# Two fused transformer blocks on one core: the order of the constant loads, of the modulation weight loads and of level 0 of the recurrence

## The edit

Four places are changed. SyncE lets fewer modulation loads go with units 6 and 7 (17 and 20 in place of 19 and 24), and from unit 8 on it counts one unit further back. GpSimd issues the loads of the three constants first, no longer behind the first unit's weights (`landed[0]`), and clears K and Q after them. VectorE's `level_keep(0)` stands at s = 10 in place of s = 11. TensorE's `level(0)` stands after half unit 9 in place of 10; the other levels stay where they were.

```diff
-ADA_LOAD = {3: 7, 4: 11, 5: 14, 6: 19, 7: 24}
+ADA_LOAD = {3: 7, 4: 11, 5: 14, 6: 17, 7: 20}
@@ SyncE
                     if 3 <= g < 16:
-                        load_ada(ADA_LOAD[g] if g in ADA_LOAD else min(ADA_DONE[g - 4] + ADA_RING, ADA_LATE))
+                        load_ada(ADA_LOAD[g] if g in ADA_LOAD else min(ADA_DONE[g - 5] + ADA_RING, ADA_LATE))
@@ GpSimd
             g.memset(ones[:, :], 1.0).then_inc(x_in, 16)
 
-            for n in ("K0", "K1", "Q0", "Q1"):
-                seq.mark(g.memset(flat(S[n]), 0.0))
-            pool.wait_ge(landed[0], 16)
             g.dma_start(ident[:, :], ident_d).then_inc(const_in, 16)
             g.dma_start(S["alibi"], alibi_d).then_inc(const_in, 16)
             g.dma_start(S["masks"], masks_d).then_inc(const_in, 16)
+            for n in ("K0", "K1", "Q0", "Q1"):
+                seq.mark(g.memset(flat(S[n]), 0.0))
             seq.wait()
@@ VectorE
-                if s == 11:
-                    level_keep(0)
                 if half and s < 22:
                     level_diff((s - 7) // 2)
-                if half == 0 and 12 <= s <= 24:
+                if half == 0 and 10 <= s <= 24:
                     level_keep((s - 10) // 2)
@@ TensorE
-                if s == 10:
-                    level(0)
-                if s % 2 and 11 <= s <= 23:
+                if s % 2 and s <= 23:
                     level((s - 9) // 2)
```

## The program it belongs to

```python
proj = xn @ w_in[layer]                  # 14 units of 256 columns
q_a, k_a, v_a, q_r, f_r, i_r, g_r = jnp.split(proj, IN_SPLITS, axis=-1)
attn = moba_attention(q_a, k_a, v_a)     # causal, with an alibi bias
rec = hgrn2(q_r, f_r, i_r, g_r, lb, rec_norm_g)
h = h + jnp.concatenate([attn, rec], axis=-1) @ w_out[layer]

# in hgrn2:
cum = jnp.cumsum(logf)
decay = jnp.where(causal, jnp.exp(cum_t - cum_s), 0.0)
scores = jnp.einsum('bhtd,bhtsd,bhsd->bhts', q, decay, k)
o = scores @ v + (q * jnp.exp(cum)) @ state

# second network, each of two layers: c (1024), ada_w (1024 x 6144)
m = jax.nn.silu(c) @ ada_w + ada_b
```

## Baseline

| | |
|---|---|
| time, median of 3 runs | 1649.17 us (1648.81 to 1652.34) |
| the profiled execution: time, span | 1652.34 us, 1650.5 us |
| TensorE busy | 1402.6 us (85%) |
| VectorE busy | 1027.7 us (62%) |
| GpSimd busy | 591.1 us (36%) |
| ScalarE busy | 492.5 us (30%) |
| mean granted TensorE clock | 0.952 |
| DMA | 454.10 MB, mean 275 GB/s over the span; 378, 325, 198 and 253 GB/s in the first four of 40 slices |
| chain that ended last, by engine | TensorE 49%, VectorE 15%, GpSimd 11%, DMA 10%, issue 10% |

### Its profile

One profiled execution on the slowest core, in us unless ns is written; L12 is line 12 of the kernel. 1 busy time (PEld: TensorE's weight loads), 2 busy tenths in 40 slices (PEclk: granted clock), 3 DMA queues, 4 the chain that ended last, 5 costly groups with the idle time before them and its releaser, 6 DMA issues.

```text
span 1650.5 us, 20006 instructions
## 1 busy us (share of the span) xinstructions
PE 1402.6 (85%) x7372; PEld 1033.0 (63%) x7372; DVE 1027.7 (62%) x1832; ACT 492.5 (30%) x827; POOL 591.1 (36%) x630
## 2 busy tenths in 40 slices
PE   7999986877777777687777789799999998989998
PEld 6888876422222222332222269799999996889998
DVE  5995679747465565665654456678887437554544
ACT  2232102111111211121221126343444556444342
POOL 1420155566666666566676610012221002100000
PEclk9999997899999999799999999999999998999999
DMA  9957498899999999999999964669995341244450
GB/s 378 325 198 253 170 392 295 337 376 345 369 370 372 368 357 371 350 348 375 368 361 367 371 270 162 256 217 319 322 316 174 135 151 77 77 149 173 177 189 25
DMA packets 113930, 454.10 MB, mean 275 GB/s; under 512 B 12032, under 2 KB 29584, under 8 KB 100544
## 3 DMA queue, kind: packets, MB, share of 16 engines
q0 software_dynamic: 81616, 297.84, 47.8%
q1 hardware_dynamic: 32240, 155.31, 26.0%
HBM read 452.06 MB, written 1.05 MB: 275 GB/s over the span
## 4 chain that ended last, share of the span: by engine, by line
PE 49%; DVE 15%; POOL 11%; DMA 10%; issue 10%; ACT 2%; another core or an unknown queue 2%; POOLq 0%; DVEq 0%; SPq 0%
PE psum L2025 14%; POOL arena L497 11%; DMA arena<-v_d,arena 8%; PE psum L2039 8%; PE psum L1686 7%; DVE arena L1274 5%; PE psum L1933 5%; PE psum L1669 3%; PE psum L1656 3%; PE psum L1699 1%; DMA arena<-u_d,arena 1%; DVE wlo L956 1%; PE psum L1723 1%; PE psum L1653 1%
## 5 line engine op out<-in xcount | busy, mean ns | idle before, releaser
L1933 PE MATMUL psum<-arena 128*128 128x512 f32 x952 | 489.2, 645 | 172.3 <-DMA arena<-v_d,arena 127.1
L1933 PEld LDWEIGHTS psum<-arena 128*128 128x128 f32 x952 | 172.6, 199 | 486.7 <-DMA arena<-v_d,arena 293.0
L1274 DVE CUSTOM_DVE_ANT_0 arena<-arena,psum 128x1024 f32<-128x1024 f32 x256 | 305.3, 1219 | 205.4 <-DMA arena<-u_d,arena 162.6
L497 POOL DMA_INDIRECT arena<-u_d,arena x256 | 244.1, 954 | 202.1 <-issue 64.6
L497 POOL DMA_INDIRECT arena<-v_d,arena x256 | 243.7, 952 | 82.8 <-issue 74.9
L956 DVE TENSOR_TENSOR wlo<-ring,whi 128x2048 fp32r<-128x2048 f32 x74 | 169.5, 2291 | 107.8 <-ACT whi L565 107.8
L699 ACT ACTIVATE arena<-ident,arena 128x128 f32<-128x128 f32 x238 | 84.0, 394 | 439.4 <-PE psum L1933 230.9
L2025 PE MATMUL psum<-xh,whi 128*128 128x256 f32 x704 | 201.2, 286 | 9.3 <-DVE xl L950 5.6
L2025 PE MATMUL psum<-xl,whi 128*128 128x256 f32 x704 | 200.5, 285 | 0.0
L2025 PE MATMUL psum<-xh,wlo 128*128 128x256 f32 x704 | 200.4, 285 | 0.0
L565 ACT ACTIVATE whi<-ring 128x2048 fp32r<-128x2048 f32 x74 | 140.7, 1901 | 27.9 <-PE psum L1686 23.4
(11 more groups left out here) (287 smaller groups left out, 2273.7 us busy)
## 6 DMA issues: line engine op xcount, KB each, us to landing
ring<-w_ffn SPq DMA_DIRECT2D x44, 1536.0 KB, 6.4
second<-w_ada POOLq DMA_DIRECT2D x64, 384.0 KB, 6.3
arena<-w_ada SPq DMA_DIRECT2D x50, 384.0 KB, 7.4
ring<-w_inproj SPq DMA_DIRECT2D x14, 1024.0 KB, 9.1
ring<-w_qkv SPq DMA_DIRECT2D x12, 1024.0 KB, 5.1
ring<-w_l0in SPq DMA_DIRECT2D x10, 1024.0 KB, 4.9
ring<-w_peerq SPq DMA_DIRECT2D x8, 1024.0 KB, 5.3
sq<-w_ada SPq DMA_DIRECT2D x14, 384.0 KB, 6.7
```

The costliest lines, as they stand in the source:

```text
L497: g.indirect_dma_start(S["rows"][:, p % GRING, :], None, u_d if kind == "u" else v_d, bass.IndirectOffsetOnAxis(S["idx"][:, n // SLOTS, n ...
L1274: v.tensor_tensor_reduce(row, row, xrow[n // SLOTS], 1.0, 0.0, ALU.mult, ALU.add, S["act"][:, n // SLOTS, n % SLOTS:n % SLOTS + 1]).then_i ...
L1933: ins = t.matmul(vacc[tt][:, at], S["diag"][:, c % DIAGS, :], row[:, at], start=(n % SLOTS == 0), stop=(n == LAST_PE[tt]))
```

## Forecast, written ahead of the run

The prediction took TensorE as the bound in the first 80 us, where the change acts. Start 3.5, level 0 1.9 and modulation weights 1.5 summed to +7 us, giving 1656 us, range 1649 to 1662.

## Measured

The kernel now needs 0.85% more time.

The kernel with the change takes 1664.49 us in the median (1662.99 to 1667.91), beside 1650.29 us before in the same measurement (1648.81 to 1652.34): the ratio is 1.0085, with a 95% interval of 1.0066 to 1.0102. It is slower by about 14 us. A loss given in us beside a ratio is the ratio applied to the time before; the two medians can lie up to 2.1 us away from that.

The account below looks back on a forecast made before the run.

Parts of the forecast that it names:

- Slower, and carried through: TensorE, gapless from 64 to 156 us, carries nearly every microsecond of level 1's later start; slower given 0.70.
- The start: First projection unit: constant loads issued at about 1 us get 1.2 to 1.5 MB ahead of its weights; +3.5 us.
- Level 0 one half unit earlier: TensorE's wait before level 0 grows from 1.95 to 5.4 us, the one before level 1 goes; +1.9 us.
- The modulation weights: Later-issued loads put VectorE's masked copies 0.5 to 1 us behind TensorE's 8.9 us period, three times; +1.5 us.
- The way to a faster kernel: Constants barely disturb first weights, lighter loading spares VectorE 2.5 us of early DMA waits; about 1645 us, chance 0.12.

## Looking back

### Why the direction was right and the size was not

**The main cause of the measured outcome** is the modulation loads of unit 8 and later, counted one unit further back. In this stage TensorE does one unit of the input projection and one level of the recurrence in turn, and VectorE copies each level's scores under a mask (the masked copy) and does the modulation's multiply-adds between. VectorE now stands before multiply-adds whose weights have only just been issued (7.41 us in the longest wait, where there was no such wait from 55 to 100 us before), and behind them in its order are copies for which TensorE waits. With the loads changed alone the kernel was 0.54% slower (8.9 us), with only the count from unit 8 on changed 0.44% (7.3 us), of 0.85% (14 us) for the whole change. In the traces of these two and of the whole change, TensorE lost 7.8 to 7.9 us between levels 2 and 4 each time. With the whole change kept and VectorE's operations moved behind the landings, the kernel was 0.37% slower, so 8 us came back.

**The parts add up.** Alone, the loads cost 0.54%, the constants 0.17% and level 0 0.16%: 0.87% together, 0.85% measured (by the medians 6.8, 3.2 and 2.9 us, 12.9 of 14.2). Each of the small two has an interval that reaches to zero or nearly so (0.01% to 0.33% and 0.00% to 0.31%), but the traces show both: 3.7 us and about 2.4 us of delay of TensorE.

**Slower, and carried through: right.** The prediction said that a later start of the recurrence's levels is carried on because TensorE runs without a gap afterwards. Level 4 was 13.34 us late and the last sum of the second norm, 92 us further on, 13.36 us late.

**The start, forecast at +3.5 us: right in mechanism and size.** The constants now load beside the first unit's weights. The first matmul waited for these weights until 12.61 us; before it began at 8.72, so that is 3.9 us. The input itself was not delayed (VectorE began at 6.24 us, before 6.15); what the constants pushed back was the weights behind it. 3.9 us at the 418 GB/s of the stretch from 8.7 to 12.6 us are 1.6 MB, where 1.2 to 1.5 were assumed. In the whole kernel's profile only 2.6 us of them were left at unit 1, because unit 0 ran in 8.78 us instead of 10.07; with the constants moved alone it didn't, and 3.8 were left. That is luck of the execution. How much of the 3.9 us a launch loses depends on it: with only the counts of units 6 and 7 changed, unit 1 began 1.37 us earlier than before and level 0 still 0.33 us later; VectorE had waited 6.5 us for modulation weights by then, so the quick unit 0 gained nothing there.

**Level 0 one half unit earlier, forecast at +1.9 us: right.** The wait before it, for a product of GpSimd, became 5.29 us (5.4 was forecast), the wait of 1.55 us before level 1 went, and TensorE lost 1.65 us between the two levels in the profile after, 2.0 us where level 0 was moved alone.

**The modulation weights, forecast at three times 0.5 us = +1.5 us: the step that failed.** The forecast was that in each of three units the masked copy, behind multiply-adds whose weights land late, comes 0.5 to 1 us late. The term was named with its mechanism and the right operations, but it measured 9.2 us between levels 1 and 4 in the trace, six times as much. Four things were mis-sized:

1. The overshoot of one period. The prediction's own figures do not give 0.5 to 1 us: 7.4 us to landing, two or three operations of 1.03 us and 1.34 us of copies are 10.8 to 11.8 us, and less the 8.9 us period that is 1.9 to 2.9 us, or 5.7 to 8.8 us in three. With these the sum would have been 11 to 14 us. Measured, from unit 6's end to the end of the second masked copy, the chain is: issue and landing about 6.1 us (weights of the unit issued at 75.37, the operation starts at 81.51), three operations at 2.13 for one and 2.14 for two, 4.3 us in all, then the copy of the unit's result, 0.68 us, which stands ahead of the masked copy and was left out, then 1.31 us. That is 12.4 us. TensorE's period was 8.7 us in the trace before (levels 2 and 3 began at 71.10 and 79.80), and the waits before level 2 and level 3, 1.33 and 2.26 us, make up 3.6 of the 3.7 us between.
2. The copy of unit 7's result was late as well, and the first attention scores wait for it: 1.98 us. The prediction watched only the masked copies.
3. TensorE's clock. The waits before level 2, level 3 and the first scores, 1.33, 2.26 and 1.98 us, sum to 5.6 us. Another 1.58 us went into level 3 (3.53 us for 1.95) and 1.67 us into the half unit behind the scores (5.39 for 3.72), where the granted clock was 0.54 and 0.69. The rows of the kernel before had shown one such stretch, a half unit of 5.31 us behind a wait of 1.95, and the prediction left further ones out of its sum. The Trainium skill, "TensorE: Matmul & The Clock Gate", in the section "Part 1: The HAM clock gate (the "warmup" mystery)", says that how busy the engine has been recently sets its clock to one of two rates; these two stretches agree, as each follows a wait, but not every such wait was followed by a slow stretch (2.02 us for level 3's matmuls behind a wait of 2.75 us, with only the count from unit 8 on changed).
4. What is lost doesn't recover. Each late unit end delays the next issue of loads, since SyncE issues them on that end. The delay grew by 1.43, 2.49 and 5.28 us from level to level. From unit 8 on the program has two operations in a unit where it had five, and VectorE had no wait for modulation weights from 91.7 to 107.6 us; two later ones, of 1.68 us before 109.36 and 4.16 us before 160.34, added nothing to the delay.

5.6 + 3.25 = 8.8 of the 9.2 us are waits and slow matmuls so named. Most of the other 0.4 us lies at the waits too: without one, a level begins 0.16 us before the modelled end of the unit ahead of it (64.19 + 7.07 against 71.10 before), and with one that overlap is lost.

**The way to a faster kernel, forecast at 0.12, did not happen.** It held that the constants would barely disturb the first weights and that lighter loading would spare VectorE early DMA waits. (The 1649.2 us before less the 2.5 us it named are 1647 us, not 1645.) The first weights came 3.9 us late, and VectorE still waited 1.01 and 2.55 us for modulation weights between 36 and 42 us. The smaller counts of units 6 and 7 alone gave a ratio of 0.9992 (0.9981 to 1.0004): no difference that can be measured.

### What to carry to other kernels

For a prefetch that is issued on an event, write down the chain from the event to what the other engine needs: issue, landing, all operations that stand before it in the in-order engine, the copy itself. Then subtract the period. Here 12.4 less 8.7 us is 3.7, and TensorE waited 3.6 us in the two waits up to the end of that chain; with only the count from unit 8 on changed, a chain of 11.3 us (71.52 to 82.82) gave a wait of 2.75. The consumers of everything else in that engine's order lose as well. A background task with slack of its own (here the modulation) becomes critical as soon as an in-order engine waits in it; moving its use behind the landing recovered 8 us without moving one load. And a wait of the matrix engine should be priced with the slower matmuls that may follow it, 3.25 us on top of 5.6 here.

### What the hardware showed beyond that

- Waits of TensorE of about 2 us were enough to be followed by a lower granted clock: 0.54 behind a wait of 2.26 us, 0.69 behind 1.98 us. But it is not certain: behind a wait of 1.33 us the sixteen matmuls of level 2 took 2.02 us, and with only the count from unit 8 on changed level 3 took 2.02 us behind a wait of 2.75 us, at a granted clock of 1.00, where it took 3.53 us behind 2.26. What decides between the two is not shown by these runs.
- The first 32 matmuls of the kernel took 8.74 to 10.07 us in these profiles, against 7.0 us for 32 of the 96 behind them (20.96 us), with no wait inside them, and the granted clock is shown as 1.00 there. Both ends of that range are from kernels with the same start (before, and with only the counts of units 6 and 7 changed). So 1.3 us between executions is noise that one pair of profiles can put down to a change; the three kernels with the constants moved gave 8.78, 9.61 and 9.95.
- The DMA engines idled for 7.5 us (0 GB/s from 59.0 to 66.5 us), and VectorE then waited 7.4 us for a modulation load that was issued only behind the unit's weights at 66.67 us.
